# Sample attention over cached keys: keys turned and scored two quads at a time, with four places for turned keys

## The chip, the cores and the metric

The kernel runs on one core of one Trainium2 chip. The metric is the device time of one execution in microseconds (us), as the median of several executions.

## The reference, cut to what matters

The reference is one inference step of a two-layer decoder trunk, for a prompt of 256 tokens and for eight samples of eight new tokens each. The change touches one part of layer 0: the dilated attention of the sample group against its cached keys and values. There are three groups of eight heads with head size 128: window 128 with step 1, window 512 with step 4, window 2048 with step 16. In every group a query sees 129 keys.

```python
for g, (win, dil) in enumerate(A_GROUPS):           # (128, 1), (512, 4), (2048, 16)
    steps = jnp.arange(win // dil + 1) * dil
    kidx = qidx[:, None] - steps[None, :]
    kv = kv_full[g][:, jnp.maximum(kidx, 0)]
    s = jnp.einsum('bqhd,bqjhd->bqhj', qb[:, :, g], kv[:, :, :, 0]) * scale + bias
    outs.append(softmax(s) @ kv[:, :, :, 1])        # and the three groups are combined by their log-sums
```

Everything is float32. For each sample the kernel reads 13 tiles of keys and 13 tiles of values, each of 128 keys by 1024 numbers (eight heads of 128).

## The kernel before, in words

The kernel is a row of six phases with a barrier of all engines between them: the even layer's input projection, `block_attend_a`, the even layer's output together with the odd layer's input projection, the odd layer's sample attention, its prompt attention, and the last output. The change is in `block_attend_a` alone, which takes about 350 us.

This phase is a loop over eight samples, called batches here, numbered 0 to 7; it also does one prompt head in every turn of the loop. A batch has 13 tiles: one for group 0, four for group 1 and eight for group 2. Keys arrive with the key index on the partitions, and a score needs the head dimension there, so every key tile is turned head by head on TensorE. A **quad** is four heads of one tile (the even ones or the odd ones), so a batch has 26 quads, q = 0 to 25.

- `quad_turn(b, q)` on TensorE (L1032): four transposes of 128x128 into one PSUM bank, `kps[q % 2]`. For q = 0, 2, 10 and 18 it first waits for a piece of the keys to land, and for q of 2 or more until the bank's last content (quad q - 2) has been copied away.
- `evac_k` (L1003): ScalarE copies the even quads and VectorE the odd quads from the PSUM bank to `ktt` in SBUF. Before, `ktt` has two places, `ktt[:, q % 2, :]`, and the copy of quad q waits until quad q - 2 has been scored (semaphore `score_tiles`).
- `quad_score(b, q)` on TensorE (L1042): four matmuls, each with 16 columns of weights (`qz`, the queries with zeros around them) against 128 turned keys, into a strip of 16 partitions of the bank `sps`. Float32 matmuls of this kind show as two records each, so a quad is x8 in the trace.

The order on TensorE is written out by hand in `scores(b)`. Before, it is: turn 0; then for every q, turn q + 1 and score q. So every quad has one change from full-width transposes to 16-column matmuls and one change back. After quad 8 the values product of one prompt head, `head_values` (L1128, L1131), is put in.

One turn of TensorE's loop is: `scores(b)`, the scores against the new keys (L1059), `head_scores` of a prompt head (L1102, L1105), `values(b - 1)` (L1081, L1087: the probabilities times the value tiles of the batch before), `head_turn` (L1114, L1119), `turn_p` (L1068, L1069) and `turn_o` (L1094). So the values of a batch are used one turn after its scores; after the loop `values(7)` runs alone.

**Transfers.** The SP queue carries keys and values, each batch in four pieces per kind, of 1, 4, 4 and 4 tiles (0.5, 2, 2 and 2 MB). There is one buffer for each kind, so a piece of the next batch's keys is issued (L908) when the quads of that piece have been turned (semaphore `turned`), and a piece of the values (L914) when `values` has used that piece (semaphore `pv_tiles`). SP's program is in order: in turn b it issues the keys of b + 1 and then the values of b, and last three small rows of new values (L919), which wait for `values(b - 1)` to end. The keys of batch 1 stand behind the values of batch 0. GpSimd's queue carries the prompt head's inputs (L961, L964, L970) and its result (L981).

Of the kernel before, what the change touches and what calls it, by code (L numbers as in the profile page):

```python
# [16 lines left out]
P = 128  # L17
# [112 lines left out]
def wait(eng, sem, value):  # L130

    if not isinstance(value, int) or value > 0:
        eng.wait_ge(sem, value)
# [692 lines left out]
def column_tile(h):  # L826
    return slice(32 * (h // 2), 32 * (h // 2) + CM)


def z_block(g, r, h):  # L830

    o = (ZN[0], Z1, Z2)[g] + r * ZB + h * CM
    return slice(o, o + CM)


def block_attend_a(nc, k):
# [6 lines left out]
    with k.scope():  # L843
# [6 lines left out]
        qz = k.sb("qz", [P, ZQ])  # L850
# [3 lines left out]
        bias = k.sb("bias_sa", [P, SA])  # L854
        s = k.sb("s_sa", [P, SA])
        stat = k.sb("stat_sa", [P, 4])
        ktt = k.sb("ktt", [P, 2, 4 * P])
        orow = k.sb("orow", [P, HD])
        ot = k.sb("ot_sa", [P, NH, NS])
        q_p, kk_p, tab_p = (k.sb(n, [P, NG, NP]) for n in ("q_pa", "kk_pa", "tab_pa"))  # L860
# [5 lines left out]
        kps = [k.ps(f"kps{i}", [P, 512]) for i in range(2)]  # L866
        sps, pps, ops, bank_x, bank_y, bank_z = (k.ps(n, [P, 512]) for n in ("sps", "pps", "ops", "bank_x", "bank_y", "bank_z"))
# [10 lines left out]
        scored, score_tiles = k.sem("sa_done"), k.sem("sa_tiles")  # L878
# [6 lines left out]
        NQUAD = 2 * len(TILES)  # L885
# [6 lines left out]
        with nc.Block() as block:  # L892
# [103 lines left out]
            def evac_k(eng, b, odd, sem, after=None):  # L996
                copy = eng.tensor_copy if odd else eng.copy
                for q in range(odd, NQUAD, 2):
                    if after and q == 13:
                        after()  # L1000
                    eng.wait_ge(turned, b * NQUAD + (q + 1))
                    wait(eng, score_tiles, b * NQUAD + (q - 1))
                    copy(ktt[:, q % 2, :], kps[q % 2][:, :]).then_inc(sem, 1)  # L1003

            @block.scalar
            def _(act):
                def one(b):
                    evac_k(act, b, 0, evac_a)
                    act.wait_ge(max_done, b + 1)
                    act.activation(s[:, :], s[:, :], ACT.Exp, bias=stat[:, 1:2], accum_out=stat[:, 2:3]).then_inc(exp_done, 1)  # L1010
                    for n, (qb, sp_) in enumerate(((1, s1_p), (0, s0_p))):
                        act.wait_ge(pp_max, b * 2 + (n + 1))
                        act.activation(sp_[:, :, :], sp_[:, :, :], ACT.Exp, bias=st_p[:, qb, 2:3], accum_out=st_p[:, qb, 3:4]).then_inc(pp_exp, 1)
                    act.wait_ge(pp_turned, b * 2 + 1)
                    act.copy(pt_p[:, 3:7, :], bank_x[:, :].rearrange("p (c n) -> p c n", n=P)).then_inc(pt_act, 1)
                    act.copy(pt_p[:, 7:9, :], bank_y[:, 0:NP].rearrange("p (c n) -> p c n", n=P)).then_inc(pt_act, 1)

                one(0)
                with act.Fori(1, NB) as b:
                    one(b)  # L1020

            @block.tensor
            def _(pe):
                def quad_turn(b, q):
                    g, r = TILES[q // 2]
                    if q % 2 == 0 and (g, r) in [(p_[0], p_[1]) for p_ in pieces]:
                        pe.wait_ge(k_in[[(p_[0], p_[1]) for p_ in pieces].index((g, r))], b * 16 + 16)
                    if q >= 2:
                        pe.wait_ge((evac_a, evac_d)[q % 2], b * (NQUAD // 2) + q // 2)
                    for j in range(4):  # L1030
                        h = 2 * j + q % 2
                        ins = pe.transpose(kps[q % 2][:, j * P:(j + 1) * P], kt[g][:, r, h * HD:(h + 1) * HD], k.ident[:, :])  # L1032
                    ins.then_inc(turned, 1)

                def quad_score(b, q):
                    g, r = TILES[q // 2]
                    pe.wait_ge((evac_a, evac_d)[q % 2], b * (NQUAD // 2) + (q // 2 + 1))
                    for j in range(4):
                        h = 2 * j + q % 2
                        first = r == 0 and q % 2 == 0  # L1040
                        last = r == (0, 3, NQ - 1)[g] and q % 2 == 1
                        ins = pe.matmul(sps[column_tile(h), g * P:(g + 1) * P], qz[:, z_block(g, r, h)], ktt[:, q % 2, j * P:(j + 1) * P],  # L1042
                                        start=first, stop=last)
                    ins.then_inc(score_tiles, 1)

                def scores(b, head=True):
                    quad_turn(b, 0)
                    pe.wait_ge(qz_ready, b * 7 + 7)
                    wait(pe, max_done, b * 1)
                    for q in range(NQUAD):  # L1050
                        if q + 1 < NQUAD:
                            quad_turn(b, q + 1)
                        quad_score(b, q)
                        if q == 8 and head:
                            head_values(b - 1)
                    for g in range(NG):
                        for h in [2 * j + half for half in range(2) for j in range(4)]:
                            o = ZN[g] + h * CM
                            ins = pe.matmul(sps[column_tile(h), NG * P + g * NQ:NG * P + (g + 1) * NQ], qz[:, o:o + CM],  # L1059
                                            knb[:, g * NH + h, :], start=(h % 2 == 0), stop=(h % 2 == 1))  # L1060
                    ins.then_inc(scored, 1)
# [60 lines left out]
                def head_values(h):  # L1122
                    pe.wait_ge(pt_act, h * 2 + 2)
                    pe.wait_ge(pt_dve, h + 1)
                    pe.wait_ge(pv_in, h * 32 + 32)
                    settle(pe, k)
                    for g in range(NG):
                        pe.matmul(bank_y[:, NP:NP + P], v_p[:, 0, g, :], pt_p[:, g, :], start=(g == 0), stop=(g == NG - 1))  # L1128
                    for g in range(NG):
                        for half in range(2):  # L1130
                            ins = pe.matmul(bank_y[:, NP + P:2 * NP], v_p[:, half, g, :], pt_p[:, NG + 2 * g + half, :],  # L1131
                                            start=(g == 0 and half == 0), stop=(g == NG - 1 and half == 1))
                    ins.then_inc(pp_pv, 1)
# [3 lines left out]
                for n in range(4):  # L1137
                    pe.matmul(sps[:, n * P:(n + 1) * P], zero[:, :], zero[:, :], start=True, stop=True)
                pe.matmul(ops[:, 0:HD], zero[:, :], zero[:, :], start=True, stop=True)
                scores(0, head=False)  # L1140
                head_scores(0)
                turn_p(0)
                head_turn(0)
                with pe.Fori(1, NB) as b:
                    scores(b)
                    head_scores(b)
                    values(b - 1)
                    head_turn(b)
                    turn_p(b)
                    turn_o(b - 1)  # L1150
# [5 lines left out]
            def _(dve):  # L1156
# [63 lines left out]
                def out_cols(b):  # L1220
                    dve.wait_ge(o_turned, b + 1)
                    dve.tensor_copy(ot[:, :, bass.ds(b * NQ, NQ)].rearrange("p (j u) i -> p j u i", u=2),
                                    ap_of(ops[:, :], P, [(32, 4), (NQ, 2), (1, NQ)])).then_inc(o_ready, 1)

                evac_k(dve, 0, 1, evac_d)

                link = Chain(dve, p_zeroed)
# [5 lines left out]
                with dve.Fori(1, NB) as b:  # L1233
                    evac_k(dve, b, 1, evac_d, lambda: head_out(b - 1))
                    softmax(b)
                    out_rows(b - 1)
                    head_weights(b)
                    fill_p(b)
                    out_cols(b - 1)
# [1279 lines left out]


PHASES = (block_even_in, block_attend_a, block_even_out_odd_in, block_sample_c, block_prompt_c, block_final,)


# [154 lines left out]
```

## Time and profile before

| | |
|---|---|
| Median of three runs | 2611.34 us (2610.41 to 2613.99) |
| Span of the profiled execution | 2613.9 us |
| Time of the profiled execution | 2613.99 us, the highest of the three |
| TensorE busy over the span | 2340.0 us (90%) |
| Mean granted TensorE clock | 0.941 of full speed |
| The phase of the change in the span | about 936 us to 1284 us |
| Transpositions of keys (L1032) | 832 matmuls, 138.2 us busy |
| Scores (L1042) | 1664 records, 87.0 us busy |
| Key and value loads (L908, L914) | 64 issues of 512 KB or 2048 KB |

Start times in the trace are microseconds from the start of the span. TensorE's records overlap, since matmuls are pipelined: the distance from one start to the next tells what a matmul costs, not its busy time. A group of equal instructions in the timeline has one line, with its start, its length to the end of its last one and its count; brackets show idle time of the engine before it and what ended it. A stretch of the windows view also shows the granted clock and the share of time in which the 16 DMA engines were busy. That share is a sum of packet times, so a full stretch shows a little over 1.

### The profile page before, as it was taken

Reading aid. Unit: us, or ns where it says so; the run is one execution under the profiler, and the core shown is the slowest. Engines: PE = TensorE matmul, PEld = TensorE weight load, DVE = VectorE, ACT = ScalarE, POOL = GpSimd, SP = SyncE. Lnnn points to the kernel's source line nnn. Section 1 sums busy time; section 2 is a strip of 40 time slices with the busy share of each in tenths; the row PEclk is TensorE's granted clock in tenths of the full one; section 3 lists DMA queues with packets and bytes.
Section 4 is the critical chain, followed back from the end, with each engine's and each line's share of the span. In section 5 each row is a group of like instructions: output and inputs, shape, how many; then the busy total and the mean of one; then the engine's idle time right before and its main releaser. Section 6 shows DMA issues by size and latency. Waiting matters only on the chain. (4 is left out here: it accounts for less than half of the span.)

```text
span 2613.9 us, 49665 instructions
## 1 busy us (share of the span) xinstructions
PE 2340.0 (90%) x18794; PEld 2091.2 (80%) x18794; DVE 1241.1 (47%) x2259; ACT 771.1 (30%) x1144; POOL 340.8 (13%) x560
## 2 busy tenths in 40 slices
PE   7699999988999958999599999976999999877597
PEld 3699999988889936767499999974888888666497
DVE  2435599943536514434255337720334434427443
ACT  1433333333323312222133223311333333214233
POOL 0100100000000012222035011003000000003022
PEclk8899999999999979999899999997999999859799
DMA  4999989977759879999787999976654554323496
GB/s 118 326 316 325 310 292 311 315 249 248 269 227 332 307 266 350 396 393 397 272 326 272 341 337 369 324 259 161 208 197 161 174 180 143 128 85 114 152 341 209
DMA packets 246793, 686.11 MB, mean 262 GB/s; under 512 B 33701, under 2 KB 67021, under 8 KB 243259
## 3 DMA queue, kind: packets, MB, share of 16 engines
q1 hardware_dynamic: 194380, 397.65, 44.2%
q0 software_dynamic: 25680, 250.05, 26.7%
q10 hardware_dynamic: 26624, 36.91, 4.0%
q8 instruction: 75, 1.23, 0.2%
q14 instruction: 34, 0.28, 0.0%
HBM read 631.32 MB, written 250.80 MB: 337 GB/s over the span
## 5 line engine op out<-in xcount | busy, mean ns | idle before, releaser
L427 DVE TENSOR_TENSOR w_lo<-w,w_hi 128x2048 fp32r<-128x2048 f32 x180 | 419.1, 2337 | 266.0 <-ACT w_hi L365 252.2
L365 ACT CAST w_hi<-w 128x2048 fp32r<-128x2048 f32 x176 | 335.1, 1907 | 678.0 <-PE zb L322 258.3
L322 PE MATMUL zb<-xh,w_hi 128*128 128x320 f32 x1664 | 493.4, 310 | 23.9 <-ACT w_hi L361 20.6
L322 PE MATMUL zb<-xT_lo,w_hi 128*128 128x320 f32 x1664 | 491.2, 309 | 0.0
L322 PEld LDWEIGHTS zb<-xh,w_hi 128*128 128x128 f32 x1664 | 313.8, 189 | 25.2 <-ACT w_hi L361 20.7
L322 PEld LDWEIGHTS zb<-xT_lo,w_hi 128*128 128x128 f32 x1664 | 313.9, 189 | 0.2
L328 PE MATMUL zb<-xh,w_lo 128*128 128x320 f32 x1664 | 266.1, 312 | 15.5 <-DVE w_lo L427 15.5
L328 PEld LDWEIGHTS zb<-xh,w_lo 128*128 128x128 f32 x1664 | 252.5, 191 | 16.5 <-DVE w_lo L427 16.5
L1989 PE MATMUL hb<-xtc,cmp_w 128*128 128x254 f32 x1024 | 252.0, 383 | 0.7 <-ACT xtc L1920 0.7
L322 PE MATMUL zc<-xh,w_hi 128*128 128x320 f32 x704 | 208.4, 311 | 1.5 <-DVE xT L434 1.4
L322 PE MATMUL zc<-xl,w_hi 128*128 128x320 f32 x704 | 207.7, 310 | 0.0
L1989 PEld LDWEIGHTS hb<-xtc,cmp_w 128*128 128x128 f32 x1024 | 182.3, 191 | 22.1 <-issue 3.8
L1032 PE MATMUL kps<-ident,ka 128*128 128x128 f32 x832 | 138.2, 292 | 17.0 <-DMA ka<-in_cache_a_kv 17.0
L1920 ACT COPY xtc<-xrb 128x512 f32<-128x512 f32 x128 | 74.9, 585 | 250.3 <-PE xrb L1979 250.3
L576 POOL DMA_DIRECT2D out<-in_cache_a_kv x100 | 49.9, 499 | 720.2 <-PE zb L322 720.2
L1003 DVE COPY ktt<-kps 128x512 f32<-128x512 f32 x104 | 71.9, 692 | 147.3 <-PE kps L1032 147.3
L1032 PEld LDWEIGHTS kps<-ident,ka 128*128 128x128 f32 x832 | 91.6, 145 | 57.7 <-issue 39.7
L322 PEld LDWEIGHTS zc<-xh,w_hi 128*128 128x128 f32 x704 | 132.7, 189 | 2.1 <-issue 1.9
L322 PEld LDWEIGHTS zc<-xl,w_hi 128*128 128x128 f32 x704 | 132.6, 188 | 0.1
L328 PE MATMUL zc<-xh,w_lo 128*128 128x320 f32 x704 | 112.5, 313 | 3.3 <-DVE w_lo L427 3.3
L1003 ACT COPY ktt<-kps 128x512 f32<-128x512 f32 x104 | 60.9, 586 | 178.7 <-PE kps L1032 178.7
L328 PEld LDWEIGHTS zc<-xh,w_lo 128*128 128x128 f32 x704 | 106.9, 191 | 3.6 <-DVE w_lo L427 3.6
(413 smaller groups left out, 3480.5 us busy)
## 6 DMA issues: line engine op xcount, KB each, us to landing
out<-in_cache_a_kv POOLq DMA_DIRECT2D x144, 960.0 KB, 6.8
w<-in_w_in_even SPq DMA_DIRECT2D x104, 1024.0 KB, 7.9
ka<-in_cache_a_kv SPq DMA_DIRECT2D x24, 2048.0 KB, 19.3
va<-in_cache_a_kv SPq DMA_DIRECT2D x24, 2048.0 KB, 22.8
w<-in_w_in_odd SPq DMA_DIRECT2D x44, 1024.0 KB, 8.0
sel<-in_cache_c_kv SPq DMA_DIRECT2D x128, 256.0 KB, 5.1
out<-in_cache_a_kv POOLq DMA_DIRECT2D x32, 1008.0 KB, 6.7
raw<-in_cache_c_kv SPq DMA_DIRECT2D x120, 256.0 KB, 4.0
```

Of the source, the lines that this page charges most:

```text
L322: ins = pe.matmul(self.banks[c][:, 0:T], self.hi[:, q % 2, j, c * P:(c + 1) * P], x[:, q * self.kq + j, :], start=(q == 0 and j == 0 and m ...
L328: ins = pe.matmul(self.banks[c][:, 0:T], self.lo[:, q, j, c * P:(c + 1) * P], self.xh[:, q * self.kq + j, :], start=False, stop=(q == self ...
L365: act.copy(self.hi[:, q % 2, :, :], self.wt[:, q % 4, :, :]).then_inc(self.hi_ready, 1)
L427: dve.tensor_tensor(self.lo[:, q, :, :], self.wt[:, q, :, :], self.hi[:, q % 2, :, :], ALU.subtract).then_inc(self.lo_ready, 1)
L576: pool.dma_start(*pieces[sent + n]).then_inc(copied, 16)
L1003: copy(ktt[:, q % 2, :], kps[q % 2][:, :]).then_inc(sem, 1)
L1032: ins = pe.transpose(kps[q % 2][:, j * P:(j + 1) * P], kt[g][:, r, h * HD:(h + 1) * HD], k.ident[:, :])
L1920: act.copy(xt[:, 2 * kv:2 * kv + 2, :, chunks:chunks + 2 * n].rearrange("p g l (u n) -> p u (g l) n", n=n), xr[:, :].rearrange("p (u c n) ...
L1989: ins = pe.matmul(hb[i][:, 0:CG * NCS], cmp.w1[:, i, l, :], xt[:, 2 * i:2 * i + 2, l % CS, l // CS:l // CS + NCS], start=(l == 0), stop=(l ...
```

## The change

`ktt` gets four places instead of two (4 KB more of SBUF per partition). TensorE turns quads 0 and 1 before the loop; then, for every second q, it turns quads q + 2 and q + 3 and scores quads q and q + 1. The copy of quad q waits until quad q - 4 has been scored, instead of q - 2. The two PSUM banks for turned keys stay. The prompt head's values product stands after quad 9 instead of after quad 8. The number of instructions, and their shapes, stay.

```diff
-        ktt = k.sb("ktt", [P, 2, 4 * P])
+        ktt = k.sb("ktt", [P, 4, 4 * P])
...
                     eng.wait_ge(turned, b * NQUAD + (q + 1))
-                    wait(eng, score_tiles, b * NQUAD + (q - 1))
-                    copy(ktt[:, q % 2, :], kps[q % 2][:, :]).then_inc(sem, 1)
+                    wait(eng, score_tiles, b * NQUAD + (q - 3))
+                    copy(ktt[:, q % 4, :], kps[q % 2][:, :]).then_inc(sem, 1)
...
-                        ins = pe.matmul(sps[column_tile(h), g * P:(g + 1) * P], qz[:, z_block(g, r, h)], ktt[:, q % 2, j * P:(j + 1) * P],
+                        ins = pe.matmul(sps[column_tile(h), g * P:(g + 1) * P], qz[:, z_block(g, r, h)], ktt[:, q % 4, j * P:(j + 1) * P],
                                         start=first, stop=last)
...
                 def scores(b, head=True):
                     quad_turn(b, 0)
+                    quad_turn(b, 1)
                     pe.wait_ge(qz_ready, b * 7 + 7)
                     wait(pe, max_done, b * 1)
-                    for q in range(NQUAD):
-                        if q + 1 < NQUAD:
-                            quad_turn(b, q + 1)
+                    for q in range(0, NQUAD, 2):
+                        for ahead in (q + 2, q + 3):
+                            if ahead < NQUAD:
+                                quad_turn(b, ahead)
                         quad_score(b, q)
+                        quad_score(b, q + 1)
                         if q == 8 and head:
                             head_values(b - 1)
```

## Rows read from the trace of the kernel before

**Rows 1.** The page's costliest groups: the transposes of the keys.
```profile
L1032 PE MATMUL kps<-ident,ka 128*128 128x128 f32 x832 | 138.2, 292 | 17.0 <-DMA ka<-in_cache_a_kv 17.0
```

**Rows 2.** Windows: stretch, length, busy PE, PEld, DVE, ACT, POOL, clock, DMA share, GB/s.
```profile
1039.00:1076.00 37.00, 36.25 (x628) 26.25 (x628) 15.38 (x39) 10.80 (x21) 8.90 (x16) 1.00 1.03 396
...
1188.00:1225.00 37.00, 36.25 (x628) 26.13 (x625) 15.38 (x39) 10.49 (x22) 8.90 (x16) 1.00 1.03 396
```

**Rows 3.** Timeline of TensorE: start, length, work; end of batch 2's scores, start of batch 3's.
```profile
1059.92 0.66 PE L1032 MATMUL kps<-ident,ka 128*128 128x128 f32 x4
1060.51 0.41 PE L1042 MATMUL sps<-ktt,qz 128*16 128x128 f32 x8
1060.85 0.66 PE L1032 MATMUL kps<-ident,ka 128*128 128x128 f32 x4
1061.44 0.41 PE L1042 MATMUL sps<-ktt,qz 128*16 128x128 f32 x8
1062.29 0.41 PE L1042 MATMUL sps<-ktt,qz 128*16 128x128 f32 x8 [0.44 <-DVE ktt L1003]
1062.52 0.60 PE L1059 MATMUL sps<-knb,qz 128*16 128x8 f32 x48
...
1065.24 5.87 PE L1081 MATMUL ops<-va,pz 128*16 128x128 f32 x208
1070.92 0.62 PE L1087 MATMUL ops<-vnew,pzn 128*16 128x128 f32 x16
1071.47 0.66 PE L1114 MATMUL bank_x<-ident,s_pa 128*128 128x128 f32 x4
...
1073.06 1.04 PE L1032 MATMUL kps<-ident,ka 128*128 128x128 f32 x8
1074.41 0.41 PE L1042 MATMUL sps<-ktt,qz 128*16 128x128 f32 x8 [0.31 <-ACT ktt L1003]
```

**Rows 4.** Timeline of TensorE: where the last quad of batch 3 and of batch 7 is scored.
```profile
1099.63 0.41 PE L1042 MATMUL sps<-ktt,qz 128*16 128x128 f32 x8 [0.44 <-DVE ktt L1003]
...
1248.99 0.41 PE L1042 MATMUL sps<-ktt,qz 128*16 128x128 f32 x8 [0.44 <-DVE ktt L1003]
```

**Rows 5.** The values tile on the SP queue: last pieces of batches 2, 6 and 7.
```profile
L914 SPq DMA_DIRECT2D va<-in_cache_a_kv x1: 372/372/372, 1071.3 to 1071.3; - x1
DMA to landing us min/median/max: 25.5/25.5/25.5
...
L914 SPq DMA_DIRECT2D va<-in_cache_a_kv x1: 4965/4965/4965, 1226.0 to 1226.0; - x1
DMA to landing us min/median/max: 26.0/26.0/26.0
...
L914 SPq DMA_DIRECT2D va<-in_cache_a_kv x1: 373/373/373, 1257.9 to 1257.9; - x1
DMA to landing us min/median/max: 16.3/16.3/16.3
```

**Rows 6.** Windows with gaps in the transfers: batch 1, and between batches 6 and 7.
```profile
1006.00:1010.00 4.00, 4.00 (x44) 3.25 (x45) 0.69 (x1) 0.67 (x2) 0.15 (x1) 1.00 0.88 317
1014.00:1018.00 4.00, 4.00 (x58) 2.34 (x56) 1.47 (x3) 1.17 (x2) 0.00 (x0) 1.00 0.56 162
1022.00:1026.00 4.00, 3.56 (x85) 2.58 (x86) 1.65 (x5) 0.58 (x1) 0.72 (x5) 1.00 0.54 176
1246.00:1254.00 8.00, 7.56 (x180) 6.03 (x181) 4.23 (x14) 2.22 (x6) 0.00 (x0) 1.00 0.42 164
```

**Rows 7.** The keys tile on the SP queue: third piece of batch 7.
```profile
L908 SPq DMA_DIRECT2D ka<-in_cache_a_kv x1: 1903/1903/1903, 1203.6 to 1203.6; - x1
DMA to landing us min/median/max: 23.9/23.9/23.9
```

**Rows 8.** Timeline of TensorE in batch 1, after a wait for keys.
```profile
997.22 1.11 PE L1032 MATMUL kps<-ident,ka 128*128 128x128 f32 x4 [4.15 <-DMA ka<-in_cache_a_kv]
...
1002.03 0.78 PE L1032 MATMUL kps<-ident,ka 128*128 128x128 f32 x4
```

## The prediction, made before the changed kernel was run

> **What bounds the kernel now.** I read the costliest groups, then windows over the phase, then TensorE's timeline, then the issues and landings of keys and values. TensorE looks like the bound: for the 832 transposes of all 208 quads it waited only 17.0 us for keys [rows 1], and in a steady stretch it is busy 36.25 of 37 us at full clock [rows 2]. Its loop repeats exactly: the last quad of batch 2 is scored at 1062.29, of batch 3 at 1099.63, of batch 7 at 1248.99, so a batch takes 37.34 us [rows 3, 4].
>
> The same windows show a second bound. The DMA share is 1.03 from the first to the last of them, which is a full stretch [rows 2]. The landings tell what a batch costs there: the last piece of batch 2's values is issued at 1071.3 and lands 25.5 us later, at 1096.8; that of batch 6 at 1226.0 + 26.0 = 1252.0 [rows 5]. That is 155.2 us for four batches, 38.8 us each, 1.46 us more than TensorE needs. The transfers run behind, and this costs nothing yet because they began with a lead. `values(2)` starts 2.95 us after the last quad of batch 3 is scored (1062.29 to 1065.24) [rows 3], at 1102.58, and reaches its last piece 3.9 us later (9 of 13 tiles at 5.68 us for 13), at 1106.5: 9.7 us after the landing. For batch 6 it is 1248.99 + 2.95 + 3.9 = 1255.8 against 1252.0: 3.8 us. The lead is nearly used up when the loop ends. So the phase has two clocks, 37.34 and 38.8 us per batch, and the change speeds up the one that is already the faster.
>
> **TensorE's part of the change.** Nothing is removed but changes of shape. A quad costs 0.93 us from turn to turn: turn to score 0.59 (1060.85 to 1061.44), score to turn 0.34 (1060.51 to 1060.85) [rows 3]. Two quads turned back to back cost 1.04 us to the end where one costs 0.66, so a turn by itself is 0.38 to 0.43 (I take 0.43, four at 0.11); a score followed by 16-column work takes 0.23 (1062.29 to 1062.52) [rows 3]. What is left, 0.16 + 0.11 = 0.27 us per quad, goes with the two changes between full-width and 16-column matmuls. That it belongs to the change and not to the semaphore waits is seen where other lines meet: 16 matmuls of L1087 take 0.55 us up to L1114 at the rate of 0.027 that L1081 has (5.68 us for 208), which leaves 0.11 for the change, with nothing else there [rows 3]. Two quads by turns cost 1.86 us, in pairs 0.86 + 0.46 + 0.27 = 1.59.
>
> The copies must keep up. A score starts at the earliest 1.35 us after its quad's turn starts on ScalarE's side (1073.06 to 1074.41) and 1.44 on VectorE's (1060.85 to 1062.29) [rows 3]. In pairs the same bank is turned into again after 1.59 us, so both are covered, VectorE by 0.15 us only; if that cover went, each pair would cost that much more. The scored-before-copied wait is now four quads back and never last.
>
> One batch by this: quads 0 and 1 turned; quad 2 waits for the first copy (1.35), quad 3 for the second (1.87), first score at 2.46, next turn at 3.03; eleven pairs of 1.59, to 20.52; the last two scores end at 21.03, because quad 25's copy is waited for. The prompt head's product (about 2.0 us, the same before and after) makes it 23.1. Before, the same stretch took 1062.52 - 1035.73 = 26.8 (batch 3's turns start at 1073.06, one period of 37.34 after batch 2's) [rows 3]. **TensorE's batch falls by 3.7 us to 33.6 us.** VectorE, ScalarE and GpSimd do the same work beside it; their share of a batch leaves them idle more than half of it [rows 2].
>
> **The transfers' part.** No byte, issue or order changes, and SP's program stays: in each turn it has the keys of b + 1, then the values of b. What moves is when TensorE frees a buffer. The values lead of 9.7 us at batch 2 now shrinks by 3.7 + 1.46 = 5.2 us a batch, and has already lost about 11 in batches 1 to 3; so from batch 3 on TensorE waits, about 5 us per batch, and the phase runs at 38.8. Of 7 x 3.7 = 26 us on TensorE, nearly all turns into waits for keys (L1032) and values (L1081). What is gained is the time in which the transfers now stand still for want of a free buffer:
>
> 1. Batch 1. The windows at 1006, 1014 and 1022 have shares of 0.88, 0.56 and 0.54 against 1.03: (0.15 + 0.47 + 0.49) x 4 = 4.4 us of standstill, as SP waits for quads 9, 17 and 25 of batch 1 to be turned [rows 6]. Counted in pairs from 997.22, where the second key piece still lands [rows 8], TensorE gets there about 1.4, 2.8 and 3.7 us earlier. The first two gaps close, the last about by half: **3.0 us**, bounds 1.5 and 4.4.
> 2. The end. After batch 6's values have landed (1252.0) only batch 7's are left, and the window 1246 to 1254 has a share of 0.42: 0.61 x 8 = 4.9 us of standstill, since `values(6)` had only begun to free the buffer [rows 6]; batch 7's last piece lands at 1257.9 + 16.3 = 1274.2 [rows 5]. After the change TensorE should stand at `values(6)` before the last piece is there. Batch 5's last piece lands at about 1210; then 4.8 us for the rest of that turn, and quad 2 of batch 7 needs the second key piece, which I put at 1219 (the third landed at 1203.6 + 23.9 = 1227.5 [rows 7], a 2 MB piece takes some 5.5, and all is 3 earlier). From there 19.7 + 2.0 of scores, 2 us for a lowered clock (below) and 2.7 up to the values give 1245.6, and batch 6's last piece lands at 1249.0. The first two pieces of batch 7 are then issued about a microsecond late: 1.3 us of standstill stay. **3.6 us**, bounds 0 and 4.9.
>
> The granted clock: after 4.15 us of idling the quads of batch 1 start 1.6 us apart in place of 0.93, for about 4.5 us (997.22 to about 1002), 2 us lost [rows 8]. A 3 to 5 us wait per batch would cost this each time; the waits that the transfers set are 5.2 us in all, so it fits in them and costs the end nothing.
>
> **Sum.** 3.0 + 3.6 = 6.6 us off the profiled execution, whose span is 2613.9 and whose time of 2613.99 is 2.65 above the median of 2611.34. From the median: 2604.7 us. The bounds of the two terms alone give 1.5 to 9.3.
>
> **Rivals.**
>
> *The transfers have room.* If the 38.8 us are not the most they can do, because transfers issued earlier also run faster, TensorE keeps its gain. Against: a share of 1.03 in every steady window [rows 2] and landings that take longer from batch to batch. At 33.6 us per batch it would be 26 us, at two to three microseconds less than 38.8 about 12 to 20: 2585 to 2599. The Trainium skill (DMA: Bandwidth & Descriptors, section "Where 436 GB/s comes from") names 435 GB/s as the ceiling of the fabric, where the windows show 396; as an estimate by that figure a batch's transfers would take about 35.3 us, TensorE would hardly wait, and the gain would be some 22 us. No run here shows such a rate for this mix.
>
> *The changes of shape are not saved.* If the 0.27 us come with each quad's semaphores, only the wait ahead of quad 25 (0.44 us) shrinks, TensorE's batch stays near 37 us, and of the standstill about 2 us go: 2609.5. Against it stands L1087 to L1114.
>
> *Slower: the clock.* After a wait for keys TensorE goes on at half clock; each pair then costs about 1.2 us more (0.67 per quad at [rows 8], of which the changes of shape are the lesser part), and from some 4 pairs on (5.2 us) TensorE is the bound again, above 38.8. If 7 of the 13 pairs of each of the last four batches run so, a batch loses 8.4 us, 3.2 more than its waits hold: 13 us in four batches, less the 3 of batch 1, no term at the end: 2621. For it: 4.15 us of idling did halve the clock. Against: it was back within 5 us at this mix [rows 8]. The Trainium skill (TensorE: Matmul & The Clock Gate, section "HAM oscillation — how this bites in real kernels") speaks against a change that replaces steady work by waits for DMA, since each burst then starts at the lower clock.
>
> *It does only half.* The pairs work as said, but TensorE comes to `values(6)` late (keys of batch 7 in the way), and the second term is near 0: 2608.
>
> **How the numbers follow.** Forecast as summed: 0.56, gains of 4 to 9.5. Only half: 0.15. Changes of shape not saved: 0.13. Transfers have room: 0.10. Clock: 0.06. 0.2% is 5.2 us, about what a measurement of this kernel can tell from no change; the limit is at 2606.1. In the forecast's case some 0.48 of the 0.56 lie beyond it, and all of the case with room: faster 0.58. Slower 0.06; within 0.36. The range leaves out the clock and the far part of the case with room: 2597 to 2611.
>
> **What would show it.** In the new timeline x8 of L1032 followed by x16 of L1042, 1.59 us from pair to pair. Waits of L1032 for keys and L1081 for values up from 17.0 by some 20 to 25 us in all, with pieces of lower clock. DMA share 1.03 throughout batches 2 to 6 and 38.8 us between their last value pieces. The windows corresponding to 1014 and 1022 at 0.9 or more, and the one after batch 6's values with about a quarter of its standstill. Wrong it would be if a batch takes 34 us in the end (room), if pairs are 1.8 us apart (changes not saved), or if waits are absent.

## The result and the profile after

The changed kernel takes 2611.97 us (median of 20 runs, 2606.77 to 2617.96). The kernel before, with as many runs, takes 2615.83 (2610.41 to 2623.88), and not the 2611.34 that its first three runs gave. The ratio is 0.9981, 95% interval 0.9972 to 0.9989: **5.0 us faster, between 2.9 and 7.3.** On another chip, in 12 runs of the changed kernel and 29 of the one before, the same pair gave 0.9975 (0.9960 to 0.9990). So the forecast gain of 6.6 us lies inside the interval, and the forecast time of 2604.7 is 7.3 us too low, outside its range of 2597 to 2611.

**Where the time went** is seen in the phase alone, from its first issue on SP to the first issue of the next phase. Timeline of SP, the kernel before:

```profile
936.43 0.37 SPq L897 DMA_DIRECT2D qsa<-zt  x1
...
1286.09 0.36 SPq L1405 DMA_DIRECT2D gcol<-in_norm_odd  x1
```

The same view of the changed kernel:

```profile
940.13 0.37 SPq L897 DMA_DIRECT2D qsa<-zt  x1
...
1283.47 0.36 SPq L1408 DMA_DIRECT2D gcol<-in_norm_odd  x1
```

349.7 us have become 343.3. The spans differ by 8.7 us (2613.9 and 2605.2), so the five phases that were not touched add 3.7 us ahead of this phase and take 6.1 off behind it. That is not the change, as the repeated profiles below show.

**TensorE's timeline** of the changed kernel, batch 2's last pairs and the start of batches 3 and 4 (compare [rows 3]):

```profile
1053.52 0.63 PE L1042 MATMUL sps<-ktt,qz 128*16 128x128 f32 x16
1054.08 1.09 PE L1032 MATMUL kps<-ident,ka 128*128 128x128 f32 x8
1055.11 0.63 PE L1042 MATMUL sps<-ktt,qz 128*16 128x128 f32 x16
...
1059.86 1.26 PE L1042 MATMUL sps<-ktt,qz 128*16 128x128 f32 x32
1060.94 0.60 PE L1062 MATMUL sps<-knb,qz 128*16 128x8 f32 x48
...
1072.83 1.22 PE L1032 MATMUL kps<-ident,ka 128*128 128x128 f32 x8 [0.31 <-ACT ktt L1003]
...
1106.42 1.22 PE L1032 MATMUL kps<-ident,ka 128*128 128x128 f32 x8 [0.31 <-ACT ktt L1003]
```

A pair takes 1.59 us (1053.52 to 1055.11), the wait of 0.44 us ahead of quad 25 has shrunk to about 0.16 (four quads at 0.23 us make 0.92, and they take 1.08, from 1059.86 to 1060.94), and a batch takes 33.59 us (1072.83 to 1106.42) where it took 37.34.

**TensorE's waits** over the phase, changed kernel; the first line answers to the 17.0 us of [rows 1]:

```profile
PE kps L1032 <- DMA ka<-in_cache_a_kv: 36.6, 7, 7.6
...
PE ops L1084 <- DMA va<-in_cache_a_kv: 7.7, 4, 3.0
```

Seven waits for keys in place of three, 19.6 us more; those for values were 7.3 and are 7.7. Of the 19.6 us, 13.8 stand in batches 5 to 7, one wait in each. Another 5.3 stand in batch 1, where TensorE waits 1.85 and 7.60 us instead of the 4.15 of [rows 8], and 0.6 in batch 0. In order of time, batch 1's long wait, and from batch 3's values on:

```profile
1001.92 1.97 PE L1032 MATMUL kps<-ident,ka 128*128 128x128 f32 x8 [7.60 <-DMA ka<-in_cache_a_kv]
...
1135.14 1.94 PE L1084 MATMUL ops<-va,pz 128*16 128x128 f32 x64 [0.17 <-DMA va<-in_cache_a_kv]
...
1145.66 1.97 PE L1032 MATMUL kps<-ident,ka 128*128 128x128 f32 x8 [5.59 <-DMA ka<-in_cache_a_kv]
1147.56 1.06 PE L1042 MATMUL sps<-ktt,qz 128*16 128x128 f32 x16
1148.55 1.23 PE L1032 MATMUL kps<-ident,ka 128*128 128x128 f32 x8
...
1184.62 1.96 PE L1032 MATMUL kps<-ident,ka 128*128 128x128 f32 x8 [4.37 <-DMA ka<-in_cache_a_kv]
...
1223.92 1.96 PE L1032 MATMUL kps<-ident,ka 128*128 128x128 f32 x8 [3.79 <-DMA ka<-in_cache_a_kv]
```

After each of these waits for keys the two turns take 1.9 us where others take 1.03: the granted clock is at the lower of its two levels (0.50 from 1145.66 to 1147.40, so 1.2 GHz in place of 2.4), and is back one or two pairs later.

**The transfers.** Windows of the changed kernel: first three that answer to batch 1's in [rows 6] (this phase starts 3.7 us later; the third is moved by 1.7 us only, since its gap comes earlier in the phase); then a steady one for [rows 2]; then the end, before batch 6's last piece lands and after (columns as in [rows 2]):

```profile
1009.70:1013.70 4.00, 4.00 (x56) 3.45 (x45) 1.10 (x2) 0.59 (x1) 0.00 (x0) 1.00 1.01 383
1017.70:1021.70 4.00, 4.00 (x67) 3.03 (x67) 2.08 (x3) 1.44 (x3) 0.00 (x0) 1.00 0.90 294
1023.70:1027.70 4.00, 4.00 (x96) 3.34 (x94) 1.71 (x5) 1.31 (x3) 1.46 (x7) 1.00 0.83 293
...
1113.00:1150.00 37.00, 31.23 (x576) 26.09 (x580) 13.71 (x38) 9.67 (x19) 9.80 (x17) 0.95 1.03 394
...
1249.00:1257.00 8.00, 8.00 (x240) 7.65 (x239) 4.05 (x15) 2.17 (x7) 0.00 (x0) 1.00 0.74 257
```

Shares of 1.01, 0.90 and 0.83 leave (0.02 + 0.13 + 0.20) x 4 = 1.4 us of standstill in these windows where there were 4.4. Single windows can miss gaps that have moved, so here is one stretch over all gaps of batch 1, from 60 to 108 us after the phase's first issue, before and changed:

```profile
996.43:1044.43 48.00, 46.11 (x716) 31.84 (x716) 17.45 (x42) 13.17 (x25) 8.89 (x16) 0.94 0.92 340
...
1000.13:1048.13 48.00, 44.05 (x755) 35.89 (x756) 18.93 (x44) 13.78 (x26) 11.03 (x17) 0.94 0.98 371
```

That is 0.11 x 48 = 5.3 us of standstill before and 0.05 x 48 = 2.4 after, 2.9 less. The last of the windows further up leaves 0.29 x 8 = 2.3 where there were 4.9. In the stretch from 1113 TensorE is busy 31 of 37 us and the transfers all the time: the bound has changed hands. The last value pieces of batches 2, 6 and 7, as in [rows 5]:

```profile
L914 SPq DMA_DIRECT2D va<-in_cache_a_kv x1: 4357/4357/4357, 1069.7 to 1069.7; - x1
DMA to landing us min/median/max: 25.8/25.8/25.8
...
L914 SPq DMA_DIRECT2D va<-in_cache_a_kv x1: 4772/4772/4772, 1227.7 to 1227.7; - x1
DMA to landing us min/median/max: 25.8/25.8/25.8
...
L914 SPq DMA_DIRECT2D va<-in_cache_a_kv x1: 776/776/776, 1255.7 to 1255.7; - x1
DMA to landing us min/median/max: 17.4/17.4/17.4
```

They land at 1095.5, 1253.5 and 1273.1: 39.5 us per batch, and 19.6 us for the last one, where before it was 38.8 and 22.2.

**Behind the last landing.** TensorE's last values and its last instruction in the phase, before and changed:

```profile
1274.17 2.50 PE L1081 MATMUL ops<-va,pz 128*16 128x128 f32 x64 [1.98 <-DMA va<-in_cache_a_kv]
...
1280.20 0.27 PE L1094 MATMUL ops<-ident,orow 128*128 128x128 f32 x1
...
1273.14 1.94 PE L1084 MATMUL ops<-va,pz 128*16 128x128 f32 x64 [2.12 <-DMA va<-in_cache_a_kv]
...
1277.56 0.27 PE L1097 MATMUL ops<-ident,orow 128*128 128x128 f32 x1
```

The same matmuls take 6.0 us before and 4.4 after. The mean granted clock of the two stretches is 0.72 and 1.00: 1.6 us of the 6.3 by which the phase is shorter are the clock after the last waits, and not the order of the quads.

### The profile page after: what moved, and what is told of

It reads as the page before. It is cut to its first block and busy times, and to the rows that moved or that the text cites. A ratio compares the mean times of both kernels' runs of the same rounds, so it can differ in the third digit from the quotient of the medians.

```text
span 2605.2 us, 49642 instructions
## 1 busy us (share of the span) xinstructions
PE 2316.2 (89%) x18794; PEld 2105.1 (81%) x18794; DVE 1242.7 (48%) x2259; ACT 771.8 (30%) x1144; POOL 338.4 (13%) x560
## 5 line engine op out<-in xcount | busy, mean ns | idle before, releaser
L322 PEld LDWEIGHTS zb<-xh,w_hi 128*128 128x128 f32 x1664 | 315.1, 189 | 24.9 <-ACT w_hi L361 20.7
L322 PEld LDWEIGHTS zb<-xT_lo,w_hi 128*128 128x128 f32 x1664 | 314.5, 189 | 0.2
L1032 PE MATMUL kps<-ident,ka 128*128 128x128 f32 x832 | 120.2, 290 | 37.6 <-DMA ka<-in_cache_a_kv 36.6
```

What stands on the lines that cost most here:

```text
L322: ins = pe.matmul(self.banks[c][:, 0:T], self.hi[:, q % 2, j, c * P:(c + 1) * P], x[:, q * self.kq + j, :], start=(q == 0 and j == 0 and m ...
```

## The experiments

Theory 1: after the change the transfers set the pace, and what is gained is their standstill. Theory 2: TensorE's saving is taken by something else (copies, clock, the prompt head).

### Half the value bytes, kernel before and changed

```diff
-                        sp.dma_start(vt[g][:, lo:hi, :], tile_src(g, lo, hi, b, 1)).then_inc(v_in[n], 16)
+                        wd = NH * HD if first else NH * HD // 2
+                        sp.dma_start(vt[g][:, lo:hi, 0:wd], tile_src(g, lo, hi, b, 1)[:, :, 0:wd]).then_inc(v_in[n], 16)
```

From batch 1 on heads 4 to 7 of the values are not loaded, so these two kernels don't compute the reference's result.

> The kernel before, but from batch 1 on only heads 0 to 3 of the value tiles are loaded (the other half of each tile keeps batch 0's values). Theory 1, transfers set the pace after the change: here they need about 30 us per batch and TensorE 37.34, so TensorE's loop stays at 37.3 us, and only the wait at the end for batch 7's values shrinks, by about 8 us: ratio to the kernel before 0.997. Theory 2, something other than transfers takes the gain: the same.

> The changed kernel with the same halved value loads from batch 1 on. Theory 1: with the transfers at about 30 us per batch TensorE keeps its whole gain, 33.6 us per batch, no waits for keys or values in batches 2 to 6, and the time is 7 x 3.7 = 26 us below the half-loading kernel before: ratio to the kernel before about 0.987. Theory 2 (copies, the clock or the prompt head's work take the gain): TensorE still waits, and the time is only some 5 to 8 us below the half-loading kernel before: about 0.994.

The kernel before with half the value bytes: ratio 0.9961 (0.9944 to 0.9978), with 0.997 expected. The changed one: 0.9885 (0.9854 to 0.9916), with 0.987 expected by theory 1. Between the two lie 0.0076 of 2619, 20 us, four times what the change gives with full loads. The phases are 340.6 and 317.8 us, 22.8 apart. TensorE's waits in the half-loading changed kernel, batches 2 to 7:

```profile
PE ops L1085 <- DMA va<-in_cache_a_kv: 0.3, 1, 0.3
```

and a batch in its timeline:

```profile
1070.65 1.22 PE L1033 MATMUL kps<-ident,ka 128*128 128x128 f32 x8 [0.31 <-ACT ktt L1004]
...
1104.25 1.22 PE L1033 MATMUL kps<-ident,ka 128*128 128x128 f32 x8 [0.31 <-ACT ktt L1004]
```

With the transfers out of the way TensorE keeps 33.6 us per batch to the end. So its saving is real, and with the full value bytes it is the transfers that take it. The 26 us were not reached since only five periods, from the values issue of batch 2 to that of batch 7, carry the full 3.74 us (18.7). Batches 0 and 1 give 2.3: TensorE comes earlier to keys of batch 1 that land no earlier, and waits 1.4 and 7.8 us there instead of 1.9. The last 1.8 come behind the last issue.

### The order with two places; the places with the old order

Two places: the changed kernel with these lines, and `q % 2` for `q % 4` in both uses of `ktt`. The second kernel is the kernel before with the same lines as the change has them.

```diff
-        ktt = k.sb("ktt", [P, 4, 4 * P])
+        ktt = k.sb("ktt", [P, 2, 4 * P])
-                    wait(eng, score_tiles, b * NQUAD + (q - 3))
+                    wait(eng, score_tiles, b * NQUAD + (q - 1))
```

> The changed order with two places for turned keys. Theory 1: the copy of quad q + 2 now waits until quad q is scored, and TensorE's next turn of that bank waits for the copy: from the score of q, 0.4 to its end, 0.6 for the copy, then the turn of q + 3 behind VectorE's 0.7, so a pair costs about 2.2 us instead of 1.59, a batch about 41.5, above both the 37.3 of before and the 38.8 of the transfers: 22 to 28 us slower than before, ratio 1.009 to 1.011. Rival: the order alone brings the gain and the places are not needed: 0.998.

> The order of before with four places for turned keys and the wait four quads back. Theory 1: the wait for a scored place never came last, so TensorE's batch stays at 37.3 us and the ratio is 1.000, within 0.1%. Rival: part of the gain is the freed place: 0.998 to 0.999.

Two places: 1.0068 (1.0042 to 1.0095), 18 us slower where 22 to 28 were expected. Its timeline of TensorE:

```profile
1124.20 0.63 PE L1042 MATMUL sps<-ktt,qz 128*16 128x128 f32 x16
1125.37 1.09 PE L1032 MATMUL kps<-ident,ka 128*128 128x128 f32 x8 [0.54 <-ACT ktt L1003]
1126.39 0.63 PE L1042 MATMUL sps<-ktt,qz 128*16 128x128 f32 x16
1127.57 1.09 PE L1032 MATMUL kps<-ident,ka 128*128 128x128 f32 x8 [0.54 <-ACT ktt L1003]
```

A pair takes 2.19 us and every one waits 0.54 us for ScalarE's copy. A batch takes 40.3 us, a little less than expected, as eleven pairs of the thirteen pay the 0.6. Four places with the old order: 0.9998 (0.9982 to 1.0013), nothing. So the places by themselves are worth nothing, and the order without them costs more than it gives; they are what lets the order work.

### More work on TensorE

```diff
                 def scores(b, head=True):
+                    if head:
+                        for n in range(28):
+                            pe.transpose(kps[0][:, 0:P], zero[:, :], k.ident[:, :])
                     quad_turn(b, 0)
```

> The changed kernel with 28 transposes of a zero tile ahead of each batch's first turn (batches 1 to 7), into the bank that quad 0 then overwrites: about 3.0 us more TensorE work per batch. Theory 1, transfers set the pace: 33.6 + 3.0 = 36.6 us is still under their 38.8 to 39.5, so the work fits into the waits for keys; the waits of L1032 and L1084 shrink, and the time is 0 to 3 us above the changed kernel (batch 1's turns and the first values of the last batch come a little later): ratio to the kernel before 0.998 to 0.9995. Theory 2, TensorE's own order still sets the end: 7 x 3.0 = 21 us above the changed kernel, ratio 1.006.

Ratio 0.9999 (0.9981 to 1.0018) against 0.9975 (0.9960 to 0.9990) for the changed kernel on the same chip: some 6 us, in the phase 351.2 against 343.1 us, 8 us. **Both expectations missed.** 21 us of work cost neither 0 to 3 nor 21. The timed runs alone would still allow the 0.9995 of theory 1; the phase, which is 343.1 to 343.3 us in three profiles of the changed kernel, does not. TensorE's waits for keys and values over the phase fall from 44.3 to 29.2 us:

```profile
PE kps L1032 <- DMA ka<-in_cache_a_kv: 20.9, 3, 7.3
...
PE ops L1087 <- DMA va<-in_cache_a_kv: 8.3, 3, 3.7
```

so 15 of the 21 us went into them. What theory 1 as I had written it left out is that the two engines start with different leads. Counted from the phase's first issue, the last value piece of batch 6 lands at 316.4 us, and `values(6)` starts at about 314.5 and reaches that piece 3.9 later, at 318: with 36.65 us per batch TensorE is the later one again, although its rate is the better by 2.5 us a batch. It is not the slower rate that sets the end of a loop of eight batches but the later of two lines. A line is a start and a rate.

### The last prompt head ahead of the last values

```diff
-                values(NB - 1)
                 head_values(NB - 1)
+                values(NB - 1)
                 turn_o(NB - 1)
...
-                out_rows(NB - 1)
                 head_out(NB - 1)
+                out_rows(NB - 1)
```

> The changed kernel, with the prompt head's last product (head_values(7)) ahead of values(7) on TensorE, and its copy ahead of the rows' copy on VectorE: it then runs while the last values are on their way. In the changed kernel 18 of its matmuls stand behind the last value piece. Theory 1, the last landing and what is behind it set the end: 2 to 3 us less than the changed kernel, ratio to the kernel before 0.997. If the end is set elsewhere: the ratio of the changed kernel, 0.998.

Ratio 0.9967 (0.9951 to 0.9983), the changed kernel beside it 0.9975 (0.9960 to 0.9990): 2 us by the medians of the ratios, with intervals that overlap, so the timed runs alone don't separate them. The timeline shows the work moved into the wait, and 8.4 us from the last landing (1269.9) to the next phase (1278.3), against 10.3 to 12.0 in the three profiles of the changed kernel (12.0 is the one with a lowered clock behind the landing):

```profile
1255.43 1.50 PE L1134 MATMUL bank_y<-pt_pa,v_pa 128*128 128x128 f32 x12
...
1269.88 3.19 PE L1084 MATMUL ops<-va,pz 128*16 128x128 f32 x64 [2.54 <-DMA va<-in_cache_a_kv]
1272.90 0.61 PE L1090 MATMUL ops<-vnew,pzn 128*16 128x128 f32 x16
```

Its phase takes 341.8 us, the shortest of all with the full loads, but only 1.3 to 1.5 less than the changed kernel's, where 2 to 3 were expected. The last 64 matmuls of the values take 3.0 us here (1269.88 to 1272.90, mean granted clock 0.57) and 1.8 in the changed kernel (1273.14 to 1274.90, clock 1.00).

### The same kernels again

> The changed kernel once more on the chip of these runs, to compare with: the same ratio as before, 0.998, and in its trace 38.8 to 39.5 us per batch between the last value pieces of batches 2 and 6.

> The kernel before once more, for a second profile of it. By the theory that the transfers have a pace of their own, the last value piece of batch 1 lands 118 to 122 us after the phase's first issue, that of batch 6 at 314.5 to 316, that of batch 7 22 to 23 us later, and the phase takes 348 to 350 us; the rest of the kernel may differ by up to 8 us.

> The changed kernel, for a third profile of it on the same chip as the other run of this job: batch 1 at 115 to 118 us after the phase's first issue, batch 6 at 313 to 313.5, batch 7 18 to 20 us later, the phase 343 to 344 us.

Landing of the last value piece of a batch, and the end, in us from the phase's first issue on SP; the rest is the span without the phase:

| kernel | batch 1 | batch 6 | batch 7 | phase | rest |
|---|---|---|---|---|---|
| before | 121.7 | 315.6 | 337.8 | 349.7 | 2264.2 |
| before, again | 118.8 | 316.1 | 341.0 | 353.8 | 2257.4 |
| old order, four places | 117.7 | 314.5 | 337.4 | 347.9 | 2259.2 |
| changed | 114.7 | 313.4 | 333.0 | 343.3 | 2261.9 |
| changed, again | 117.1 | 312.9 | 331.1 | 343.1 | 2256.9 |
| changed, third | 115.0 | 312.8 | 332.7 | 343.1 | 2269.2 |
| changed, with more work | 117.1 | 316.4 | 339.3 | 351.2 | 2265.5 |

The expectations held, but for the second profile of before, whose last batch took 24.9 us and whose phase 353.8, and for two landings of batch 6 that lie 0.1 and 0.2 us outside. The means of the three with the old order are 119.4, 315.4, 338.7 and 350.5, of the three changed ones 115.6, 313.0, 332.3 and 343.2. The phase gains 7.3 us in this comparison, 2.4 of it by batch 6, 4.0 in the last batch, 0.9 behind it. The 0.9 go with the clock: behind the last landing pass 10.3 to 10.5 us in the three of these six profiles where TensorE had its full clock there, and 11.9 to 12.8 in the three where it had not (two of the old order, one of the changed). The rest of the kernel, which is the same in all, varies by 12 us between these profiles.

## Why the prediction was right and wrong

**Right: what bounds, and TensorE's part.** Both clocks of the phase were there. The pair of 1.59 us, the batch of 33.6 and the copies that just keep up all stand in the trace, and the half loads show that it is the transfers that turn the saving into waiting. That the 0.27 us per quad belong to the changes of shape is shown as well: the changed kernel has as many semaphore waits per quad and only half of the changes, and the time went with those. Waits for the copies don't explain it: in [rows 3] quad 24 is scored 1.52 us after its turn starts (1059.92 to 1061.44), and the copies need 1.35 to 1.44.

**Right in the sum, wrong in place: the waits.** The waits for keys and values grew by 20 us, as forecast (20 to 25), but not where forecast. About 5 us were to come in every batch from batch 3 on. In the trace batches 3 and 4 wait for no keys, batches 5 to 7 make 13.8 us, and another 5.3 stand in batch 1; that the sum agrees is luck in part. The prediction let the lead of 9.7 us shrink by about 11 in batches 1 to 3. This step left out that the transfers come forward too, which the second term of the sum does count, as 3 us: at `values(2)` TensorE was 9.0 us earlier (157.12 in place of 166.15 us from the phase's first issue), and the landing 4.9 earlier, so 5.6 us of lead were left.

**The first term of the sum** (standstill in batch 1, 3.0 us): the three windows give 4.4 - 1.4 = 3.0, the stretch of 48 us 2.9. Over the three profiles of each order the same stretch has shares of 0.92, 0.93 and 0.95 against 0.98, 0.97 and 0.99, which is 2.2 us by the means, and the landings of batch 6 give 2.4. Batch 1's landings alone are 3.8 earlier, batch 2's already only 2.7. So the term is about 2.3, somewhat less than forecast. **The second term** (the end, 3.6 us): 4.0 by the landings. I had left 1.3 us of standstill and the window shows 2.3, which makes the term smaller; but the last batch takes 22.9 and 24.9 us in the other two profiles with the old order, where the one I had shows 22.2. Together 6.4, with the 0.9 behind the last landing 7.3 in the phase, and 5.0 (2.9 to 7.3) in the timed runs: the 6.6 stand as a size. In the profile pair that the sum was made for there is luck in them: by the landings that pair gives 2.2 and 2.6 where 3.0 and 3.6 were forecast, and the 1.6 us that fill the phase up to 6.3 are the clock behind the last landing, which the sum put at nothing.

**Wrong: the level, and with it the time and the range.** The step that failed is "from the median: 2604.7 us". It took the median of three runs, 2611.34, as the kernel's time, and the range was made of the bounds of the two terms and of the rivals alone. The same kernel has a median of 2615.83 in 20 runs and of 2619.09 in 24 runs of another comparison, and the phases outside the change differ by 12 us between profiles. Three runs that spread over 3.6 us showed none of this. Of the 7.3 us by which the time was missed, 4.5 are the level: 2615.83 less 6.6 would have been 2609.2, inside the range. The rest is the gain, which is 3.9 between the two medians of 20 (5.0 by the ratio). The range should have carried some 5 us for the level on each side, which is as much as the effect. A reader should trust the difference of that prediction and not its absolute figure.

**The rivals.** *The transfers have room* fell: from 1039 to 1226 the windows show 391 to 394 GB/s and a share of 1.03 throughout, and a batch takes 39.0 to 39.5 us. The Trainium skill (DMA: Bandwidth & Descriptors, section "Where 436 GB/s comes from") puts the ceiling of the fabric at 435 GB/s; this mix of large loads and the prompt head's smaller ones stays a tenth below it while the engines are busy all the time. *The changes of shape are not saved* fell with the 1.59 us. *The clock* happened in its small form: after waits of 3.8 to 5.6 us the first pair costs 2.9 us in place of 1.59 (1145.66 to 1148.55), and the mean granted clock of such a stretch is 0.95. It came back within one or two pairs. In batches 5 and 6 the loss lies inside the waits. In batch 7 the first two pairs lose 1.5 us (1223.92 to 1228.64), and these delay `values(6)` and with it the issue of batch 7's values, as the prediction had it with 2 us. The Trainium skill (TensorE: Matmul & The Clock Gate, section "HAM oscillation — how this bites in real kernels") describes just this fall after waits for DMA, and the trace agrees. *It does only half* did not come: the second term is there in all three profiles.

**What the reasoning lacked** came out in the experiment with more work. I had argued with rates (33.6 against 38.8), and the sum came close because its terms were taken from standstill windows. But the same rates with 36.65 would have promised that 3 us a batch more are free, and they cost 8 us. The phase before ended with its two lines 3.8 us apart, as the prediction says of batch 6; a change to either one moves the end only until it meets the other. By the means of the profiles that is what happened: `values(6)` starts 6.2 us earlier (309.2 in place of 315.4 us from the phase's first issue), which is the 3.8 and the 2.4 by which the transfers themselves came forward, and TensorE reaches batch 6's last piece at 313.1, just when it lands (313.0).

## What to carry to other kernels

Before pricing a saving on the busiest engine, follow the landings of its loads from batch to batch: if they come later each time, a second bound is on its way, and the saving is worth the distance between the two lines at the end and what the second line itself gains by it, not its own size. Count start and rate of both lines, since over a short loop the one with the better rate can still end last. And when the effect is a few tenths of a per cent, state a difference; the level of three runs says less than the effect.

## What the runs showed that I had not expected

Phases that no one touched take 2256.9 to 2269.2 us in seven profiles, so a comparison of two spans says nothing below half a per cent, while the phase of the change repeats within 0.2 us for the changed kernel and within 6 for the old order. And the pace of the transfers is 38.6 to 39.6 us per batch for the same bytes in the six profiles of the two kernels and the old order with four places, with no clear relation to the order: 38.8 on average over batches 2 to 6 in one profile of the kernel before and 39.4 in its second, 39.5 in one of the changed kernel and 39.0 in another. SP itself was held up too. In the kernel before its four issues of a batch's values took 5.6 us in batch 2 and 15.5 in batch 6, as the transfers fell behind; with the buffers freed early they took 20 us, and a single issue, of 512 KB, up to 8.4.
